# Values of the neighbourhood attention: one product over both heads of a pair in place of one per head, and a loop on TensorE

### What does this kernel compute?

```python
def row_block(r):
    rs = jnp.clip(r - kh // 2, 0, rows - kh)
    qr = lax.dynamic_index_in_dim(qg, r, axis=1, keepdims=False)
    qr = qr.reshape(bsz, N_COL_BLOCKS, NA_QCOLS, NA_HEADS, HEAD_DIM)
    kr = lax.dynamic_slice_in_dim(kg, rs, kh, axis=1)[:, :, kcol]
    vr = lax.dynamic_slice_in_dim(vg, rs, kh, axis=1)[:, :, kcol]
    s = jnp.einsum('bnqhd,brnchd->bhnqrc', qr, kr).astype(jnp.float32) * scale
    ...
    p = jax.nn.softmax(s.reshape(s.shape[:4] + (-1,)), axis=-1).reshape(s.shape).astype(vr.dtype)
    o = jnp.einsum('bhnqrc,brnchd->bnqhd', p, vr)
    return o.reshape(bsz, GRID_W, D_NA)
```

### Which lines change?

The value product of a key group is made once for both heads: 128 weight columns (the queries of both heads) and 128 moving columns (the values of both), into 128 partitions by 128 columns of PSUM. Half of each result, one head's queries with the other head's values, is not used. VectorE takes the two useful quarters out in two operations, so `o_evac` counts two for a step, and the waits on it are doubled. TensorE runs the first head pair, the middle two in a loop, and the last, in place of four written out.

```diff
             def store_group(hp, g):
-                sp.wait_ge(o_evac, 2 * (NKG * hp + g + 1))
+                sp.wait_ge(o_evac, 4 * (NKG * hp + g + 1))
...
                 def evac_pT(s):
-                    dve.wait_ge(o_evac, base + s - 1 if s >= 1 else base)
+                    dve.wait_ge(o_evac, 2 * (base + s - 1) if s >= 1 else 2 * base)
...
-                    o = bank[6 + s % 2][:, 0:P].rearrange("p (n d) -> p n d", n=2)
-                    r = na_st[:, 8 + 2 * (s % 2):10 + 2 * (s % 2)].unsqueeze(2).to_broadcast([P, 2, HD])
-                    nc.vector.tensor_tensor(na_o[g % 2][:, 2 * (s % 2):2 * (s % 2) + 2], o, r, ALU.mult).then_inc(o_evac, 1)
+                    for half in range(2):
+                        rows = slice(half * HD, (half + 1) * HD)
+                        o = bank[6 + s % 2][rows, 0:2 * P].rearrange("p (n d) -> p n d", n=2)[:, :, half * HD:(half + 1) * HD]
+                        r = na_st[rows, 8 + 2 * (s % 2):10 + 2 * (s % 2)].unsqueeze(2).to_broadcast([HD, 2, HD])
+                        nc.vector.tensor_tensor(na_o[g % 2][rows, 2 * (s % 2):2 * (s % 2) + 2], o, r, ALU.mult).then_inc(o_evac, 1)
...
-                    pe.wait_ge(o_evac, base + s - 1 if s >= 1 else base)
+                    pe.wait_ge(o_evac, 2 * (base + s - 1) if s >= 1 else 2 * base)
                     for n in range(2):
                         for k, kg in enumerate(keys):
-                            for half in range(2):
-                                rows = slice(half * HD, (half + 1) * HD)
-                                last = nc.tensor.matmul(bank[6 + s % 2][rows, n * HD:(n + 1) * HD],
-                                                        na_pT[s % 2][:, n, k * P + half * HD:k * P + (half + 1) * HD],
-                                                        vals[:, 4 * kg + 2 * (s % 2) + n, hp * P + half * HD:hp * P + (half + 1) * HD],
-                                                        start=(k == 0), stop=(k == len(keys) - 1))
+                            last = nc.tensor.matmul(bank[6 + s % 2][:, n * P:(n + 1) * P], na_pT[s % 2][:, n, k * P:(k + 1) * P],
+                                                    vals[:, 4 * kg + 2 * (s % 2) + n, bass.ds(hp * P, P)],
+                                                    start=(k == 0), stop=(k == len(keys) - 1))
                     last.then_inc(o_done, 1)
...
-            for hp in range(NPAIR):
-                head_pair(hp)
+            first_then_loop(pe, NPAIR - 1, head_pair)
+            head_pair(NPAIR - 1)
```

### What does the profiler show before the change?

The page is one execution under the profiler, slowest core; times in us unless marked ns, Lnnn a source line. Parts: engine busy times, 40 slices in busy tenths (PEclk is TensorE's granted clock), DMA queues, the critical chain, the costliest instruction groups (busy, mean ns, idle before and its releaser), DMA issues.

```text
span 1248.2 us, 18969 instructions
## 1 busy us (share of the span) xinstructions
PE 1172.1 (94%) x6758; PEld 951.7 (76%) x6758; DVE 649.2 (52%) x1244; ACT 468.8 (38%) x982; POOL 265.6 (21%) x384
## 2 busy tenths in 40 slices
PE   6999999999998999999999999999994999999955
PEld 5888888878886777888889788768684888887732
DVE  6332232311114788433367564655466998885247
ACT  6322222200104667211225333445323667674223
POOL 3222222200002223001101000000004233554344
PEclk9999999999998999999999999999996999999978
DMA  9573443763129412442214001732598899979966
GB/s 312 136 239 118 119 159 109 250 158 73 34 56 225 113 27 78 148 158 94 84 25 133 2 1 68 249 121 103 201 346 304 319 386 340 374 291 357 403 263 242
DMA packets 112268, 225.26 MB, mean 180 GB/s; under 512 B 39862, under 2 KB 52158, under 8 KB 112062
## 3 DMA queue, kind: packets, MB, share of 16 engines
q1 hardware_dynamic: 88942, 168.64, 40.8%
q0 software_dynamic: 17856, 43.02, 10.3%
q10 hardware_dynamic: 5392, 12.59, 3.0%
HBM read 180.89 MB, written 69.78 MB: 201 GB/s over the span
## 4 chain that ended last, share of the span: by engine, by line
PE 81%; DVE 5%; DMA 4%; issue 3%; ACT 3%; SPq 2%; POOL 1%; DVEq 0%; ACTq 0%; POOLq 0%
PE bank L565 17%; PE bank L567 17%; PE bank L566 16%; PE bank L2294 5%; PE bank L2070 4%; PE bank L2222 3%; PE bank L2092 3%; PE bank L2260 2%; PE bank L2079 2%; PE bank L2016 2%; PE bank L2231 2%; PE bank L2156 1%; DMA at<-y_mix 1%; PE bank L2280 1%; DVE at L560 1%
## 5 line engine op out<-in xcount | busy, mean ns | idle before, releaser
L565 PE MATMUL bank<-at,at 128*128 128x512 f32 (+1 forms) x1192 | 442.3, 371 | 5.9 <-DVE at L560 3.4
L567 PE MATMUL bank<-at,at 128*128 128x512 f32 (+1 forms) x1192 | 431.8, 362 | 0.0
L566 PE MATMUL bank<-at,at 128*128 128x512 f32 (+1 forms) x1192 | 431.0, 362 | 0.0
L565 PEld LDWEIGHTS bank<-at,at 128*128 128x128 f32 x1192 | 226.1, 190 | 40.6 <-DVE at L560 3.9
L567 PEld LDWEIGHTS bank<-at,at 128*128 128x128 f32 x1192 | 225.7, 189 | 35.2
L566 PEld LDWEIGHTS bank<-at,at 128*128 128x128 f32 x1192 | 226.2, 190 | 32.3
L560 DVE TENSOR_TENSOR at<-at,at 128x1024 fp32r<-128x1024 f32 (+2 forms) x162 | 181.6, 1134 | 86.7 <-ACT at L555 84.0
L555 ACT ACTIVATE at<-at 128x1024 fp32r<-128x1024 f32 (+2 forms) x162 | 154.4, 988 | 146.7 <-DVE at L1529 47.5
L894 POOL TENSOR_TENSOR at<-at 128x1 f32<-128x1 f32 x88 | 24.7, 281 | 501.7 <-ACT at L1259 282.2
L2294 PE MATMUL bank<-at,at 128*128 128x512 f32 x156 | 74.2, 597 | 3.3 <-ACT at L1333 3.3
L1006 POOL DMA_INDIRECT y_tok<-at,at x39 | 39.5, 1013 | 132.5 <-DVE at L1867 95.9
(11 more groups left out here) (214 smaller groups left out, 1409.6 us busy)
## 6 DMA issues: line engine op xcount, KB each, us to landing
at<-in_w_exp_gate SPq DMA_DIRECT2D x39, 512.0 KB
at<-in_w_exp_up SPq DMA_DIRECT2D x39, 512.0 KB
at<-in_w_exp_down SPq DMA_DIRECT2D x39, 512.0 KB
at<-y_tok SPq DMA_DIRECT2D x24, 512.0 KB, 9.7
at<-in_w_in SPq DMA_DIRECT2D x6, 1024.0 KB, 11.3
xT_hi_all<-at POOLq DMA_DIRECT2D x12, 512.0 KB, 3.9
xT_lo_all<-at POOLq DMA_DIRECT2D x12, 512.0 KB, 5.7
at<-xT_hi_all SPq DMA_DIRECT2D x3, 2048.0 KB, 12.0
```

Source lines behind the costliest of these rows:

```text
L565: nc.tensor.matmul(out, w_hi, x_hi, start=(k == 0), stop=False)
L566: nc.tensor.matmul(out, w_lo, x_hi, start=False, stop=False)
L567: last = nc.tensor.matmul(out, w_hi, x_lo, start=False, stop=(k == len(terms) - 1))
```

### What were the times without the change?

| what | value |
|---|---|
| time, median of 3 (lowest to highest) | 1249.72 us (1248.45 to 1250.49) |
| the profiled execution: its own time, its span | 1249.72 us, 1248.2 us |
| TensorE busy, whole span | 1172.1 us (94%) |
| VectorE, ScalarE, GpSimd busy | 649.2, 468.8, 265.6 us |
| 418 to 448 us, the second head pair: TensorE busy | 29.37 of 30.00 us |
| the same stretch: VectorE, ScalarE, GpSimd busy | 24.09, 20.33, 8.12 us |
| the same stretch: granted TensorE clock, DMA share | 1.00, 0.23 |

### What did the forecast say?

The prediction took TensorE to set the pace in the attention's four head pairs. Values 18 us, VectorE 1 us and the loop 2 us summed to 21 us slower: 1271 us forecast, between 1263 and 1283 us.

### Faster or slower?

The kernel now needs 0.77% more time.

The changed kernel took 1259.64 us (median of four, 1257.91 to 1259.79) against 1249.18 us for the kernel before (median of four). Over all 22 runs of the changed kernel the median is 1258.77 us, a ratio of 1.0077, 95% interval 1.0064 to 1.0088: 9.6 us slower, between 8 and 11. The forecast was 1271 us with a range of 1263 to 1283 us: the direction held, the size was twice the measured one.

What follows compares the result with a forecast made beforehand.

Steps and rivals of the forecast that it cites:

- That TensorE bounds the stage, so that longer value products reach the end: Four head pairs of the attention: TensorE sets the pace, so what the value groups gain should appear in the end.
- The size of the value groups themselves: Value groups on TensorE: 8 records cost 0.85 us, 12 cost 1.27 us, plus up to 0.13 us; 18 us counted.
- The step that failed: Sum for the attention's head pairs: values 18, VectorE 1, loop 2, together 21 us, with no term for the scores.
- a fixed 0.13 us in each half-width value group: Value groups before the change: about 0.13 us per group that belongs to no matmul record.
- The loop, counted at 2 us with 9 us as the worst: Two head pairs looped on TensorE's queue: register operations add up to 9 us, most hidden; 2 us counted.
- The second scaling on VectorE, counted at 1 us: VectorE's scaling: a second operation adds about 0.3 us to 48 steps; 1 us counted, for the head pairs' ends.

### Why the prediction had the direction right and the size wrong

**The main cause.** The kernel is about 10 us slower (8 to 11) because 48 groups of value products grew by 16.8 us in all on TensorE's path, and about 7 us of that came back in the scores. Before the change TensorE went in each step from 128-column work to 64-column value products and back. The score group behind the half-width values then took 1.06 us (two key groups) or 1.49 us (three), and 0.87 or 1.29 us once the values were full width too.

**That TensorE bounds the stage, so that longer value products reach the end: right.** The value products took 27.8% of the chain of waits in the second head pair before and 41.4% after. The stage ended 8.4 us later, and the profiled span grew by 8.7 us.

**The size of the value groups themselves: right.** The forecast took a full-width record at 106 ns, from a product with full weights and 64 moving columns, and bracketed the sum at 14 to 21 us. A group of 8 records took 0.89 us and one of 12 took 1.34 us, 111 ns a record, against 0.61 and 0.85 us before. That is 0.28 us in 32 groups and 0.49 us in 16: 16.8 us.

**The step that failed: it asked only what the changed instructions cost, and left out what they cost their neighbours.** The forecast saw a fixed 0.13 us in each half-width value group, and did not ask where it came from or whether the group behind had such a share too; its sum put the scores at no change. They had such a share: 0.19 to 0.20 us in each score group behind the values. On the chain of waits nine of twelve score groups in a pair stand there, 36 in all: 7.0 us given back, which the sum lacked. (The first score group of the second to fourth pair stands behind values too, but from the last value product of a pair to the exponential of the next it took 1.13 to 1.14 us before and after the change, so nothing came back there.) The trace before showed it side by side, 0.86 us for a score group behind transposes and 1.06 us for one of the same size behind the values. With the 7.0 us the forecast's 21 us becomes 14 us; the values' 16.8 us in place of 18 and a loop that cost nothing in place of 2 us bring it to 11 us.

**That this is the change of array width was shown, not only argued.** With as many value records as after the change, but over 64 weight columns, the scores went back to 1.06 and 1.49 us. With the kernel before reordered so that transposes stood behind the half-width values, the scores fell to 0.87 us and the transposes rose from 0.44 to 0.59 us. With each full-width product made as two half-width ones, the kernel took 1270.67 us, 1.83% above the one before, where full-width products (loop written out in both) stood at 0.74%. The Trainium skill, "TensorEngine Tiling (Array Packing)", section "Key Properties", says that changing the tiling mode drains TensorE, while moving between tiles of one mode does not. The trace agrees: between groups of different width the weights of the next one start no earlier than its first matmul, and 0.11 to 0.21 us ahead of it where the width stays.

**The loop, counted at 2 us with 9 us as the worst: free.** With the loop written out the kernel stood at 1.0074 (1.0057 to 1.0091), with it at 1.0077 (1.0064 to 1.0088), and the second pair took 32.03 and 32.02 us. Its register operations (48 of 46 ns in the line of the values, 32 in that of the scores) show nowhere on the chain of waits.

**The second scaling on VectorE, counted at 1 us: fits, but is not settled.** Alone on the kernel before it measured a ratio of 1.0007 (0.9997 to 1.0017), between nothing and 2 us; the second to fourth pair of the one profiled execution took 1.4 us longer. An operation over 64 partitions took 289 ns, as long as one over 128 (292 ns). VectorE had room for it: in the second pair it was busy for 24.09 of 30 us before and 25.24 us after the change.

**The sum.** 16.8 us for the values less 7.0 for the scores is 9.8 us. Two kernels that differ in the products alone (both with two scalings, and with all head pairs written out) bear it out: their four pairs took 117.91 us with half-width and 127.35 us with full-width products, 9.4 us apart, and their times lie 8.1 us apart. With about 1 us for VectorE the sum is 11 us, at the upper end of the measured 8 to 11 us. In the two profiled executions the stage ended only 8.4 us later, and that is partly chance. The first pair's values began 1.14 us earlier after the change (388.46 against 389.60 us). And before the change the granted clock was 0.50 (1.2 GHz) from 390 to 393 us, behind a wait of 2.00 us for the transfer of the values, and the first pair took 28.09 us, against 29.01 us after; in the kernel with two scalings and half-width products, with the clock at 1.00 (2.4 GHz) there, it took 26.52 us. The second to fourth pair grew by 2.52, 2.85 and 3.22 us. No run shows whether the earlier start or the clock belongs to the change.

### What carries over to other kernels?

Where a change alters the shape of TensorE's work, price the groups before and behind it as well: look in the trace for the same group behind different neighbours, and take the difference as the price of the boundary. Half-width products are cheap in a run of their own kind (30 ns for each record added to a group here), but each visit to them from full-width work cost about 0.33 us here (some 0.13 on the way in, 0.20 on the way out), so a short visit keeps only part of the gain. A cost at a boundary moves with the order of the work: putting something else behind the narrow products moved it and did not remove it.

### What did the runs show of the hardware?

Two half-width products into different halves of the PSUM partitions ran side by side: 8 value records on one half, and 16 on both halves, took the same 1.02 us for a group (128 moving columns each). A change of width cost 0.20 us ahead of the scores and 0.15 us ahead of the transposes, so its price depends on what follows.
